# Recurrent inverse with the unit matrix in each level's first product: two products copied in place of two products added

## The edit

In each level the unit matrix is added to y1 when it is taken out of PSUM. The product `q_inv` times (unit + y1) is then the new transposed inverse itself, and (unit + y1) times `q_inv` the new inverse, so that both are copied out and nothing is added to them any more. The work changes hands: DVE takes y1 out of PSUM (with the addition of the unit block), ACT copies tn, ACT copies qn at levels 2 and 3, DVE copies qn at levels 4 to 6. The products on PE have the sizes that they had.

The hand-written orders change with it. On PE, `lora_g` moves from behind qn6 to behind y14, `norm` from y14 to y15, `var` from y15 to y16, `bonus` from y16 to behind W, and KV ahead of U. On ACT, kk_sq moves ahead of G and `gate` ahead of tn5. On DVE, `lo` moves ahead of y13, the scan behind y13, kmod apart from ka, and rbar, khat and p_end from ahead of qn6 to behind it. In the streams tile y12 stands ahead of y_bonus and y_gate, and `lo` ahead of y13 (in that place it was ahead of tn3). The diff, cut to its core (the lists at the top say the same as the orders below):

```
-                pe.wait_ge(s_rwd, V[f"tn{lv - 1}", X])
+                pe.wait_ge(s_rwa, A[f"tn{lv - 1}", X])
...
         def pe_tn(pe, X, step, lv):
-            if lv > 2:
-                pe.wait_ge(s_rwd, V[f"qn{lv - 1}", X])
-            pe.wait_ge(s_rwa, A[f"y1{lv}", X])
+            pe_inverse_keys(pe, X, lv)
+            pe.wait_ge(s_rwd, V[f"y1{lv}", X])
...
             pe_y1(pe, X, step, 4)
-            pe_norm(pe, X + 1, step)
+            pe_lora_g(pe, X + 1, step)
             pe_tn(pe, X, step, 4)
             pe_qn(pe, X, step, 4)
             pe_y1(pe, X, step, 5)
-            if X:
-                pe.wait_ge(s_rwa, A["v_tok", X])
-                pe_var(pe, X - 1, step, 6)
+            pe_norm(pe, X + 1, step)
             pe_tn(pe, X, step, 5)
             pe_qn(pe, X, step, 5)
             pe_y1(pe, X, step, 6)
+            if X:
+                pe.wait_ge(s_rwa, A["gate", X + 1])
+                pe_var(pe, X - 1, step, 6)
+            pe_qn(pe, X, step, 6)
+            pe_KV(pe, X, step)
+            pe_U_W(pe, X, step, 6)
             pe_bonus(pe, X + 1, step)
-            pe_qn(pe, X, step, 6)
-            if X:
-                pe.wait_ge(s_rwa, A["y_log", X - 1])
-            pe_lora_g(pe, X + 1, step)
-            pe_U_W(pe, X, step, 6)
-            pe_KV(pe, X, step)
...
+        def act_tn(act, X, step, lv):
+            act.wait_ge(s_rwe, E[f"tn{lv}", X])
+            step(act.activation(t_inv.rearrange("p (h c) -> p h c", h=2), ps[:, 1:3, 256:512], ACT.Copy), f"tn{lv}")
+
+        def act_qn(act, X, step, lv):
+            act.wait_ge(s_rwe, E[f"qn{lv}", X])
+            step(act.activation(q_inv, ps[:, 3, :], ACT.Copy), f"qn{lv}")
...
             act_tokens(act, X, step)
-            act_y1(act, X, step, 2)
+            act_tn(act, X, step, 2)
+            act_qn(act, X, step, 2)
             if X > 1:
                 act_y_hi(act, X - 2, step, "hi--")
             act_sigmoid(act, X + 1, step, 0)
+            act_kk_square(act, X + 1, step)
             act_G(act, X, step)
-            act_y1(act, X, step, 3)
+            act_tn(act, X, step, 3)
+            act_qn(act, X, step, 3)
             act_sigmoid(act, X + 1, step, 1)
-            act_kk_square(act, X + 1, step)
...
+            step(dve.tensor_tensor(blocks(y1), ps[:, 0:2, 0:256].rearrange("p h (j c) -> p h j c", j=4),
+                                   rwc["eye"].rearrange("p (h j c) -> p h j c", h=1, j=1).broadcast_to([P, 2, 4, HEAD]),
+                                   ALU.add), f"y1{lv}")
...
-            step(dve.tensor_tensor(q_inv, q_inv, ps[:, 3, :], ALU.add), f"qn{lv}")
+            step(dve.tensor_copy(q_inv, ps[:, 3, :]), f"qn{lv}")
...
             dve_gram_k(dve, X, step)
             if X > 1:
                 dve_y_bonus(dve, X - 2, step, "y_bonus--")
+            dve_y1(dve, X, step, 2)
+            if X > 1:
                 dve_y_gate(dve, X - 2, step, "y_gate--")
-            dve_tn(dve, X, step, 2)
-            dve_qn(dve, X, step, 2)
             dve_kkr(dve, X + 1, step)
             dve_sig_g(dve, X + 1, step)
-            dve_scan(dve, X + 1, step)
-            dve_tn(dve, X, step, 3)
-            dve_qn(dve, X, step, 3)
             if X > 1:
                 dve_lo(dve, X - 2, step, "lo--")
+            dve_y1(dve, X, step, 3)
+            dve_scan(dve, X + 1, step)
+            dve_y1(dve, X, step, 4)
             if X:
                 dve_yc(dve, X - 1, step, 7, "yc-")
-            dve_tn(dve, X, step, 4)
             dve_qn(dve, X, step, 4)
+            dve_y1(dve, X, step, 5)
             dve_floor(dve, X + 1, step)
+            dve_ka(dve, X + 1, step)
+            dve_qn(dve, X, step, 5)
+            dve_y1(dve, X, step, 6)
             dve_kmod(dve, X + 1, step)
-            dve_tn(dve, X, step, 5)
-            dve_qn(dve, X, step, 5)
+            dve_qn(dve, X, step, 6)
             dve_rbar_khat(dve, X + 1, step)
             dve_p_end(dve, X + 1, step)
-            dve_qn(dve, X, step, 6)
             if X:
                 dve_yn(dve, X - 1, step, "yn-")
             dve_abar(dve, X + 1, step)
```

More of the change, by code:

```diff
@@ L80 @@
     "prompt": """
-        gk0 gk1 y_bonus-- y_gate-- tn2 qn2 kkr+ sig_g+ e+ scan+ tn3 qn3 lo-- yc- tn4 qn4 floor+ ka+ kmod+
-        tn5 qn5 rbar+ khat+ p_end+ qn6 yn- kk+ abar+ kka+ bhat+ u0 bonus+ gb0+ sadd0 s0 gb1+ u1 q_first+ q_unit+
+        gk0 gk1 y_bonus-- y12 y_gate-- kkr+ sig_g+ lo-- y13 e+ scan+ y14 yc- qn4 y15 floor+ ka+ qn5 y16 kmod+
+        qn6 rbar+ khat+ p_end+ yn- kk+ abar+ kka+ bhat+ u0 bonus+ gb0+ sadd0 s0 gb1+ u1 q_first+ q_unit+
         sadd1 s1
@@ L85 @@
     "streams": """
-        gk0 gk1 y_bonus-- y_gate-- tn2 qn2 lo-- tn3 qn3 yc- qn4 y0 u yt spread yc yn- y_bonus- y_gate- yn sadd0 s0 lo- y_bonus
+        gk0 gk1 y12 y_bonus-- y_gate-- lo-- y13 yc- y14 qn4 y0 u yt spread yc yn- y_bonus- y_gate- yn sadd0 s0 lo- y_bonus
         sadd1 s1 y_gate lo sadd2 s2 sadd3 s3 so1 so3
@@ L94 @@
     "prompt": """
-        tanh_w+ tanh_g+ t_first b_tok k_tok v_tok a_tok y12 hi-- sig_w+ G y13 sig_a+
-        kk_sq+ y14 y_sq- p+ p_inv+ y15 log+ y_log- y16 y_inverse- inverse+ W gate+
+        tanh_w+ tanh_g+ t_first b_tok k_tok v_tok a_tok tn2 qn2 hi-- sig_w+ kk_sq+ G tn3 qn3 sig_a+
+        tn4 p+ p_inv+ y_sq- gate+ tn5 log+ y_log- y_inverse- inverse+ W
         u0 y_affine- u1 yt0 yt1
@@ L99 @@
     "streams": """
-        t_first b_tok k_tok v_tok a_tok prompt_state y12 hi-- y13 G y14 y_sq- W uST
+        t_first b_tok k_tok v_tok a_tok prompt_state tn2 qn2 hi-- G tn3 qn3 y_sq- W uST
         u y_log- y_inverse- y_sq y_affine- y_log y_inverse hi- y_affine hi so0 so2
@@ L109 @@
         q_turn gram_k turn_b turn_k turn_v turn_a y12 lora_wa+ tn2 qn2 G y13
-        mean- tn3 qn3 y14 norm+ tn4 qn4 y15 var- tn5 qn5 y16 bonus+ qn6 lora_g+ U W KV
+        mean- tn3 qn3 y14 lora_g+ tn4 qn4 y15 norm+ tn5 qn5 y16 var- qn6 KV U W bonus+
         WS0 YB0 gram_b+ BU0 YA0 WS1 YB1 BU1 YA1
@@ L1930, in dve_streams @@
             dve_floor(dve, 0, step)
+            dve_ka(dve, 0, step)
             dve_kmod(dve, 0, step)
@@ L2028, in build @@
         LAST = TT - 1
+        Q_BY_ACT = (2, 3)
         def sp_rwkv_loads(sp):
@@ L2126, in dve_scan, with dve_ka @@
             step(dve.tensor_tensor_scan(t1, reset_s if X == LAST else reset_p, t0, 0.0, ALU.mult, ALU.add), "scan+")
-        def dve_kmod(dve, X, step):
+        def dve_ka(dve, X, step):
             dve.wait_ge(s_rwa, A["sig_a", X])
@@ L2133, in dve_kmod @@
                                           op0=ALU.add, op1=ALU.mult), "ka+")
+        def dve_kmod(dve, X, step):
             dve.wait_ge(s_rwd, V["ka", X])
@@ L2328, in pe_y1, with pe_inverse_keys @@
             step(mm, f"y1{lv}")
+        def pe_inverse_keys(pe, X, lv):
+            if lv == 2:
+                pe.wait_ge(s_rwd, V["q_unit", X])
+            elif lv - 1 in Q_BY_ACT:
+                pe.wait_ge(s_rwa, A[f"qn{lv - 1}", X])
+            else:
+                pe.wait_ge(s_rwd, V[f"qn{lv - 1}", X])
         def pe_tn(pe, X, step, lv):
-            if lv > 2:
-                pe.wait_ge(s_rwd, V[f"qn{lv - 1}", X])
-            pe.wait_ge(s_rwa, A[f"y1{lv}", X])
+            pe_inverse_keys(pe, X, lv)
+            pe.wait_ge(s_rwd, V[f"y1{lv}", X])
             for j, h, hh in each_head():
@@ L2340, in pe_qn @@
         def pe_qn(pe, X, step, lv):
-            pe.wait_ge(s_rwd, V[f"qn{lv - 1}", X] if lv > 2 else V["q_unit", X])
-            pe.wait_ge(s_rwa, A[f"y1{lv}", X])
+            pe_inverse_keys(pe, X, lv)
+            pe.wait_ge(s_rwd, V[f"y1{lv}", X])
             for hh in range(8):
@@ L2368, in pe_U_W @@
             pe.wait_ge(s_rwd, V[f"qn{last}", X])
-            pe.wait_ge(s_rwa, A[f"y1{last}", X])
+            pe.wait_ge(s_rwd, V[f"y1{last}", X])
             pe.wait_ge(s_rwa, A["G", X])
@@ L2394, in pe_chunk @@
                 pe.wait_ge(s_rwd, V["bonus", X + 1])
+            elif X:
+                pe.wait_ge(s_rwa, A["y_log", X - 1])
             else:
@@ L2632, in act_rwkv_tile @@
             act_sigmoid(act, X + 1, step, 0)
+            act_kk_square(act, X + 1, step)
             act_G(act, X, step)
-            act_y1(act, X, step, 3)
+            act_tn(act, X, step, 3)
+            act_qn(act, X, step, 3)
             act_sigmoid(act, X + 1, step, 1)
-            act_kk_square(act, X + 1, step)
-            act_y1(act, X, step, 4)
+            act_tn(act, X, step, 4)
+            act_decays(act, X + 1, step)
             if X:
                 act_y_square(act, X - 1, step, "y_sq-")
-            act_decays(act, X + 1, step)
-            act_y1(act, X, step, 5)
+            act_gate(act, X + 1, step)
+            act_tn(act, X, step, 5)
             act_log(act, X + 1, step)
@@ L2730, in dve_gram_k, with dve_y1, blocks @@
                                        same(rwc["tril_s" if X == LAST else "tril_p"], 4), ALU.mult), f"gk{h}")
[L2732 to L2739, removed]
+        def dve_y1(dve, X, step, lv):
```

(9 more changed lines are left out.)

13 lines of the change are left out of this document (3 added, 10 removed).

## The computation

```
def rwkv7_scan(s0, r, w, k, v, a_, b_):
    def step(s, inp):
        r_t, w_t, k_t, v_t, a_t, b_t = inp
        sa = jnp.einsum('bhij,bhj->bhi', s, a_t)
        s = s * w_t[:, :, None, :] + sa[..., :, None] * b_t[:, :, None, :] + v_t[..., :, None] * k_t[:, :, None, :]
        return s, jnp.einsum('bhij,bhj->bhi', s, r_t)
```

## The kernel as it stood

| | us |
|---|---|
| median of three runs | 2524.2 |
| lowest and highest of them | 2515.45, 2524.44 |
| the profiled execution | 2520.34 |
| its span, first to last instruction | 2518.5 |
| PE busy | 2441.3 |
| DVE busy | 1500.0 |
| ACT busy | 1077.5 |
| POOL busy | 138.0 |

### Profiler output for the unedited kernel

The page is one execution under the profiler, slowest core; times in us unless marked ns, Lnnn a source line. Parts: engine busy times, 40 slices in busy tenths (PEclk is TensorE's granted clock), DMA queues, the critical chain, the costliest instruction groups (busy, mean ns, idle before and its releaser), DMA issues. The chain is left out here.

```text
span 2518.5 us, 46249 instructions
## 1 busy us (share of the span) xinstructions
PE 2441.3 (97%) x18529; PEld 2222.4 (88%) x18529; DVE 1500.0 (60%) x2111; ACT 1077.5 (43%) x1873; POOL 138.0 (5%) x150
## 2 busy tenths in 40 slices
PE   8999999999888988999999999999999999999998
PEld 7998998899667877998999899899889779988997
DVE  7754764423646866873674687267462478735754
ACT  5532543322645654452353445245352444523542
POOL 0000001000104421000000100000010010000001
PEclk9999999999999999999999999999999999999999
DMA  4322324222480004322234332233413132322332
GB/s 134 84 91 69 84 68 149 66 69 67 147 265 20 4 26 129 84 75 92 75 83 134 109 93 75 89 86 91 140 56 96 63 101 84 92 80 73 91 107 102
DMA packets 285466, 229.41 MB, mean 91 GB/s; under 512 B 24924, under 2 KB 237046, under 8 KB 285320
## 3 DMA queue, kind: packets, MB, share of 16 engines
q1 hardware_dynamic: 285320, 227.38, 30.0%
HBM read 212.43 MB, written 14.91 MB: 90 GB/s over the span
## 5 line engine op out<-in xcount | busy, mean ns | idle before, releaser
L544 PE MATMUL ps<-row_hi,hid_hi 128*128 128x512 f32 x880 | 345.9, 393 | 0.0
L544 PE MATMUL ps<-row_hi,hid_lo 128*128 128x512 f32 x880 | 344.9, 392 | 0.0
L544 PE MATMUL ps<-row_lo,hid_hi 128*128 128x512 f32 x880 | 344.8, 392 | 0.0
L485 DVE TENSOR_TENSOR row_lo<-row_raw,row_hi 128x512 fp32r<-128x512 f32 x200 | 140.8, 717 | 267.1 <-ACT row_hi L477 267.0
L477 ACT ACTIVATE row_hi<-row_raw 128x512 fp32r<-128x512 f32 x200 | 124.1, 629 | 409.7 <-DMA row_raw<-in_ffn_w_out_dram 218.1
L544 PEld LDWEIGHTS ps<-row_lo,hid_hi 128*128 128x128 f32 x880 | 165.3, 188 | 36.8
L544 PEld LDWEIGHTS ps<-row_hi,hid_hi 128*128 128x128 f32 x880 | 165.3, 188 | 35.9
L544 PEld LDWEIGHTS ps<-row_hi,hid_lo 128*128 128x128 f32 x880 | 165.3, 188 | 35.8
L736 PE MATMUL ps<-t_hi,pair_hi 128*128 128x320 f32 x608 | 188.3, 310 | 2.6 <-DVE hid L1017 2.6
L736 PE MATMUL ps<-act_lo,pair_hi 128*128 128x320 f32 x608 | 188.2, 310 | 0.0
L736 PE MATMUL ps<-t_lo,pair_hi 128*128 128x320 f32 x608 | 188.2, 310 | 0.0
(11 more groups left out here) (453 smaller groups left out, 5696.6 us busy)
## 6 DMA issues: line engine op xcount, KB each, us to landing
pair_raw<-in_ffn_w_in_dram SPq DMA_DIRECT2D x104, 512.0 KB, 5.2
row_raw<-in_ffn_w_out_dram SPq DMA_DIRECT2D x160, 256.0 KB, 3.0
ring_raw<-in_ffn_w_in_dram SPq DMA_DIRECT2D x72, 512.0 KB, 5.2
pair_raw<-in_even_w_in_dram SPq DMA_DIRECT2D x22, 512.0 KB, 3.8
x_memory<-x SPq DMA_DIRECT2D x15, 512.0 KB, 2.6
x<-x_memory SPq DMA_DIRECT2D x15, 512.0 KB, 4.2
norm_buf<-in_norm_g_dram SPq DMA_DIRECT2D x12, 512.0 KB, 5.4
x<-in_x_prompt_dram SPq DMA_DIRECT2D x8, 512.0 KB, 4.4
```

Source lines behind the costliest of these rows:

```text
L485: dve.tensor_tensor(row_lo[n][:, :], raw, row_hi[n][:, :].bitcast(F32), ALU.subtract).then_inc(s_row_lo, 1)
L544: mm = pe.matmul(ps[:, bank, :], a[:, k, t * P:(t + 1) * P], w[n][:, :], start=(k == 0 and w is row_hi and a is left_hi), stop=(k == kt - ...
```

## On the chip

New time over old: 1.0043, so close to no change.

Over six runs of each the changed kernel took a median of 2531.66 us (2529.35 to 2534.38) and the kernel before 2520.22 (2515.45 to 2524.44): a ratio of 1.0043, 95% interval 1.0032 to 1.0054. The forecast was 2527 with a range of 2517 to 2535, and a chance of 0.90 for no change beyond 0.5%. The profiled execution of the changed kernel has a span of 2530.5 us, that of before 2518.5. Before's median of six lies at its profiled execution (2520.34), so the doubt about that median in the prediction is gone.

A forecast was written before the change was run, and what follows sets the result against it. TensorE, busy 97% of the span, was taken as the bound; tile 0 -0.2, tile 1 +2.0, tiles 2 and 3 +1.65 each, streams +1.8, together +6.9 on 2520.3, gave 2527 us, range 2517 to 2535.

The forecast's parts named there:

- doubt about that median: Whole kernel: profiled execution lay 3.9 below the three-run median 2524.2; a median of that sort would give 2531.
- The evictions: All five tiles: PSUM add 0.686, ACT copy 0.597, DVE qn copy 0.69; saving only one DVE instruction per tile.
- G: Tiles 1 to 3: `mean` waits for ACT's later G copy, 1.6 later in tile 2; net +1.1, +0.7, +0.7.
- y14's 0.90: Tile 2 before: y14 waited 0.90 for DVE's tn3 add behind the scan; claimed to vanish in tiles 2 and 3.
- The fillers: Prompt tiles: moved filler products remove small TensorE pauses; -0.3 a tile (0 to -0.6), -0.4 in tile 0.
- the -0.4 for tn3's wait: Tile 0, which has no `mean`: a shorter wait for tn3 goes, -0.4 (0 to -0.9).
- bhat: Prompt tiles: next tile's gram_b waits for bhat, delayed behind qn6; +1.24 a tile (0.6 to 1.5), tile 0 +0.6.
- announced pause of about 1.3: Sign in the new profile: TensorE pauses about 1.3 before gram_b in prompt tiles, with bhat as releaser.
- The streams tile: Streams tile: y13 waits behind y_bonus, y_gate and lo, which meet POOL's spread_v; +1.8, between +0.2 and +2.6.
- the upper end: Streams tile: y_gate and lo each stand until a POOL product ends; about +2.6, tn3 at 906.8 against 904.03.
- rival (b): Tiles 1 to 3: new waits make TensorE's clock fall, 2.4 each, +14, 2541; decides near pause of 2.86; chance 0.05.
- the prediction's own signs of being wrong: Stage: gram_b follows YB0 at once, `mean` follows y13 as soon as before, or the clock falls below 1.00.

The follow-up runs named there:

- G first: Changed kernel with ScalarE's copy of G right behind qn2 and VectorE's y13 add ahead of lo in the prompt tiles; 2527.76 us.
- rbar alone: Changed kernel with rbar alone put back ahead of qn6 in VectorE's queue of the prompt tiles; 2530.16 us.
- the run with four products: Changed kernel with four unused 128x512 TensorE products put ahead of tn3 in the streams tile; 2528.82 us.
- before with rbar late: Kernel before the change, with only rbar, khat and p_end moved behind the copy qn6 in VectorE's queue; 2525.75 us.
- all mended: Last run: changed kernel with VectorE's old streams order, G behind qn2, y13 ahead of lo, y14 ahead of scan, rbar ahead of qn6; 2521.07 us, ratio 1.0005.
- spread_v late: Changed kernel with POOL's spread_v put behind both lt copies and waiting for VectorE's lo in the streams tile; 2524.39 us.
- the run with twelve products: Changed kernel with twelve unused 128x512 TensorE products put ahead of tn3 in the streams tile; 2540.00 us.
- streams order of before: Changed kernel with only VectorE's queue of the streams tile put back to the order before the change; 2524.18 us.

## Looking back

### Why the prediction was right, and where it was not

- **The evictions: right.** DVE's copy of qn took 692 ns in the mean (13 of them), the y1 add 687 (23), an ACT copy 597: no price changed against the earlier trace rows, and in the last run the same evictions go with the time of before.
- **G: right in kind and size.** `mean` waits 1.17, 1.56 and 1.54 in tiles 1 to 3 with ACT's G as releaser; from y13's start to its own it is 2.17 in tile 1 and 2.69 in tiles 2 and 3 for 1.06 (+1.11 and +1.63; +1.1 and +1.6 said). y14's 0.90 is gone. From `q_turn` to y14 tile 1 grew by 1.02 (+1.1 said), tiles 2 and 3 by 0.62 and 0.64 (+0.7 said).
- **The fillers: a little too small.** From y14 to the copy qn6 tile 2 takes 9.28 for 9.73, so -0.45, tile 1 as much and tile 3 -0.26 (-0.3 said).
- **Tile 0: the -0.4 for tn3's wait did not come.** y12 to y14 takes 7.97 for 7.54, and from 7.42 to 7.97 in the kernels above that leave this part of after as it is; the tile came out at +0.03 for -0.2.
- **bhat: right, 0.2 too large.** From qn6 to gram_b it is 1.07 more (1.24 said; alone in the old kernel also 1.07, and 1.01 on the tile). The three moved instructions put off bhat's start by 1.27 (3.26 behind qn6 in the earlier trace rows, 4.53 now), where I had charged 1.38 as the distance from the first's start to the last's end; and of the old slack of 0.26 nearly all was used, not half: 1.27 - 0.20 = 1.07. The announced pause of about 1.3 reads 0.76 in the bracket, since before gram_b began while YB0's last products were still under way. (L2390 of the kernel before is WS0 and L2398 is YB0, the other way round than the list of steps has it.)
- **The streams tile: the term that failed.** +1.8 was taken out of +0.2 to +2.6, and it came to +6.4. Two things were missed. The row of the kernel before had `lo` blocked by spread_v, and I let y_gate and lo meet it. But y12's add, put in front, pushes y_bonus behind the start of spread_v as well: y_bonus and y_gate were the two that met POOL's two products, and hi and lo came after that, on top (lo ended at 913.88, 7.78 behind y12's product; the bound made it 7.4). That makes tn3 3.23 late, 0.6 beyond the upper end (whose own numbers, 906.8 less 904.03, make 2.8 and not 2.6). By the lock that the Trainium skill states ("SBUF — State Buffer", "Who interferes with whom") the term was to be that upper end; the measured one lies beyond it, because that end was worked out for y_gate and lo, and y_bonus met spread_v too.
- **The second miss is rival (b) in another place.** I put the clock's fall at the two new waits in tiles 1 to 3 and let it decide near a pause of 2.86. The streams tile's pause of 3.86 was past that mark, but I had sized the delay as 1.8 and asked no further; with the 0.82 that tn3 waited before, 1.8 makes 2.6 and the upper end 3.4, so the mark lay inside the bounds of the term. One of the prediction's own signs of being wrong, a clock of the stage below 1.00, came true here. It fell in all three profiles that have this pause unfilled (after, G first, rbar alone), and the way from tn3 to `ra` took 3.5, 1.6 and 2.2 us more than the 8.57 of the run with four products; the 3.5 of after hold the second fall, at U.
- **And rival (b) in its own place was not so far off.** In the profile of after the clock held through tiles 1 to 3. But it fell in 6 of the 18 tiles 1 to 3 of the six profiles with the waits for G, each time within about 2 us behind `mean`'s start, with a cost of 1.2 to 1.4 each, about half of the 2.4 that the prediction charged. All six are among the twelve tiles 2 and 3, where `mean` starts 2.68 or 2.69 behind y13 in every one of these kernels, whatever the bracket reads (1.0 to 1.95); none is among the six tiles 1, where it is 2.16 or 2.17. In the four profiles without these waits (before, before with rbar late, G first, all mended; at most 1.65 from y13 to `mean`) none of the 12 tiles has a fall. One of the six, tile 2 with spread_v late, `mean` at 845.39:

```profile
845.00:846.00 1.00, 0.61 (x2) 0.30 (x2) 0.97 (x3) 0.24 (x1) 0.92 (x2) 1.00 0.00 0
846.00:847.00 1.00, 1.00 (x26) 0.59 (x28) 1.00 (x1) 0.00 (x0) 0.94 (x2) 0.79 0.00 0
847.00:848.00 1.00, 1.00 (x35) 1.00 (x30) 0.20 (x1) 0.48 (x1) 0.72 (x1) 0.50 0.06 16
```

So waits shorter than 2.86 were followed by falls, and the same wait in another execution was not. That the wait is the cause fits these counts and wasn't tried by itself.

**The spread-out sum**: prompt tiles +4.2 (predicted +5.1), streams +3.2 by the order and +3.2 behind it, the clock's 3.5 less 0.3 (predicted +1.8 together), outside the stage +1.4. The 2531.7 lie just above the forecast's own span of 2523 to 2531, and inside the range only for the 3.9 that I had added for the median, a doubt that six runs did away with. That the range held is luck: the direction and the prompt tiles were right, the streams tile was not. Nor is +2.5 to +10.5 what the bounds make, as the prediction says: added up all low and all high they make -0.5 and +12.1, and the 11.4 between the medians lie within, near the upper end.

### What to carry to other kernels

When evictions change engines, walk every queue that an old eviction left and a new one enters: with the orders mended the time here was that of before within 0.15%, and what cost 11 us were places in queues and the clock behind them. A step put ahead of others in a queue pushes those others into somebody else's time, so look at what runs on the neighbour engine at the new time, not at the old one. And once a forecast makes a pause on TensorE, price the clock behind it at that place, with the sum at the upper end of its bounds.

### What the runs showed of the hardware that was not expected

- VectorE and GpSimd worked by turns: an addition and a product of 128x512 with both inputs in SBUF took 2.13 and 2.27 beside a GpSimd pair that itself went from 3.75 to 4.19, and 1.05 and 1.10 beside GpSimd's smaller mask products. An add with one input in PSUM beside the same GpSimd pair took 0.69.
- Keeping TensorE at work with products that nobody uses shortened the stage: four products, 3.70 us together, in a pause of 3.86 won 3.5 us behind it.
- In the run with twelve products the clock fell at U, behind pauses of 0.90 and 0.79 only and some 6 us after 10.6 us of unbroken work; in after it fell at U as well, behind 0.92 and 0.78; with the streams order of before it fell in `ra`, which took 4.92 for 3.92. In the profiles of the seven other kernels pauses of the same size at the same places left it at 1.00. Why is open.
